# The first input products split by halves of the features, and a modulation part folded later

## The diff under test

In the first layer the parts are loaded, multiplied and folded in the order shift 0, scale 0, shift 1, scale 1, so that the first half of the features has its scales after two parts. The weights of the first slot are loaded in halves of the features instead of halves of the columns, one behind each pair of parts. The first four column tiles have a bank each; their products over the first four feature tiles stand before the last parts, and those over the other four after them. The second half of the features is copied out unscaled and scaled in place. Products that nobody reads (`unread`) are put into the first waits. The constants are loaded in two pieces, the layer vectors after one part, and the slot of the queries ahead of the small weights. In both layers `mod6` stands between `q0` and `q1`, and `mod7` with the sums 7 and 8 behind `cT`; in the experts the first hidden tile is split ahead of the next weights. `next_rows(0)` and its fold move some banks later.

```diff
+FIRST_CHUNKS = (0, 2, 1, 3)
...
-        p = [("fst0", "b"), ("fst1", "b"), ("vec", "w"), ("mod0", "w"), ("mod1", "w"), ("fst2", "b")] + turned
-        p += [("mod2", "w"), ("fst3", "b"), ("mod3", "w")]
-    p += [(f"rf{j}", "a") for j in range(6)]
-    p += [("mod4", "v"), ("mod5", "v"), ("q0", "v"), ("q1", "v"), ("mod6", "v"), ("mod7", "v")]
+        p = [("fst0", "b"), ("vec", "w"), ("mod0", "w"), ("fst1", "b"), ("fT01", "a"), ("fT00", "a"), ("fT11", "v"), ("fT10", "v"),
+             ("mod1", "w"), ("rf00", "a"), ("rf01", "a"), ("fst2", "b"), ("rf10", "a"), ("rf11", "a"), ("fst3", "b"),
+             ("mod2", "w"), ("mod3", "w")]
+    p += [(f"rf{j}", "a") for j in range(2, 6)]
+    p += [("mod4", "v"), ("mod5", "v"), ("q0", "v"), ("mod6", "v"), ("q1", "v")]
...
+                    c0 = 512 * FIRST_CHUNKS[j]
+                    sp.dma_start(dst, w_mod[0, 512 * h:512 * h + 512, c0:c0 + 512].rearrange("(k p) n -> p k n", p=P)
                                  ).then_inc((s_modx if j % 2 else s_modl)[h], 16)
-                if j == 1:
+                if j == 0:
                     load_vectors(0)
-            for half, sem_ in enumerate((s_first, s_slot[0])):
-                c0 = IN_SLOTS[0][0] + 256 * half
-                sp.dma_start(ring[:, 0, :, 256 * half:256 * half + 256],
-                             w_in[0, :, c0:c0 + 256].rearrange("(k p) n -> p k n", p=P)).then_inc(sem_, 16)
+                if j % 2:
+                    k0, c0 = 4 * (j // 2), IN_SLOTS[0][0]
+                    sp.dma_start(ring[:, 0, k0:k0 + 4, :], w_in[0, P * k0:P * k0 + 512, c0:c0 + 512].rearrange("(k p) n -> p k n", p=P)
+                                 ).then_inc((s_first, s_slot[0])[j // 2], 16)
+            load_in(0, 1)
             load_mod(0, FIRST)
-            load_in(0, 1)
             for h in range(2):
                 sp.wait_ge(s_modu[h], FIRST)
             load_in(0, 2)
             load_mod(0, 5)
+            sp.dma_start(cst[:, C_EARLY:C_END], table[:, C_EARLY:C_END]).then_inc(s_late, 16)
+            filled(sp, 0, "rf11")
+            load_in(0, 3)
...
+                def half_cols(b, n, c):
+
+                    for k in range(4 * c, 4 * c + 4):
+                        if c and n == 0:
+                            if k < KD - 1:
+                                pe.wait_ge(s_hv, k - 3)
+                            else:
+                                pe.wait_ge(s_ha, 1)
+                            hold()
+                        last = mm(b[:, 0:SEQ], ring[:, 0, k, n * P:(n + 1) * P], actT[:, k, :], start=k == 0, stop=k == KD - 1)
+                    return last
...
+                    first = fill(l, "fst0")
+                    unread("fT00", 5, 2 * P)
+                    first_rows(0, first, (0,))
+                    unread("fT00", 2, 2 * P)
+                    first_rows(0, first, (1,))
                     vectors()
-                    to_T()
-                else:
-                    first_rows(0), first_rows(1)
-                    vectors()
-                    mod(0), mod(1)
-                    first_rows(2)
-                    to_T()
+                    mod(0)
+                    second = fill(l, "fst1")
+                    first_rows(1, second, (0,))
+                    for t in range(TB):
+                        b = {half: fill(l, f"fT{t}{half}") for half in (1, 0)}
+                        pe.wait_ge(s_xn, t + 1)
+                        for half in (1, 0):
+                            turned(f"fT{t}{half}", b[half], t, half)
+                    first_rows(1, second, (1,))
+                    mod(1)
+                    unread("fst2", 4, 2 * P)
+                    emptied(l, "fT00"), emptied(l, "fT10")
+                    pe.wait_ge(s_first, 16)
+                    opened = [fill(l, "rf00")]
+                    half_cols(opened[0], 0, 0)
+                    opened.append(fill(l, "rf01"))
+                    half_cols(opened[1], 1, 0)
+                    first_rows(2, fill(l, "fst2"))
+                    for n in (2, 3):
+                        opened.append(fill(l, f"rf1{n - 2}"))
+                        half_cols(opened[n], n, 0)
+                    first_rows(3, fill(l, "fst3"))
                     mod(2)
-                    first_rows(3)
                     mod(3)
-                for name in (("hT10", "hT11") if l else ("fT01", "fT11")):
-                    emptied(l, name)
+                    unread("rf4", 2, 2 * P)
+                    pe.wait_ge(s_slot[0], 16)
+                    for n in range(4):
+                        done(f"rf{n // 2}{n % 2}", half_cols(opened[n], n, 1))
...
-                tok("q0", 0, 0, 384, 0), tok("q1", 0, 0, 384, 1)
-                mod(6), mod(7)
+                tok("q0", 0, 0, 384, 0)
+                mod(6)
+                tok("q1", 0, 0, 384, 1)
+                pe.wait_ge(s_late, 16)
...
                 done("cT", cols(b, SEQ, 1, 0))
+                mod(7)
...
+                    first_sums(0)
+                    free(A(actT[:, 4:8, 0:P], take("fT01")[:].rearrange("p (k t) -> p k t", k=4), ACT.Copy))
+                    first_sums(1)
+                    turned_scaled("fT00", 0)
+                    first_sums(2), first_sums(3)
+                    drained(act, l, "fT01"), drained(act, l, "fT11")
+                    act.wait_ge(s_am, 2)
+                    A(actT[:, 7], actT[:, 7], ACT.Identity, scale=amod[:, 7:8], bias=modc[:, 7:8]).then_inc(s_ha, 1)
...
+                    if n == 1:
+                        both(hidden_high, 0, s_hTs)
...
-                    mod_out(2 + half)
-                    drained(dve, l, f"mod{2 + half}")
+                    mod_out(2 * half), mod_out(2 * half + 1)
...
+                    free(v.tensor_copy(actT[:, 4:8, P:2 * P], take("fT11")[:].rearrange("p (k t) -> p k t", k=4)))
+                    first_scales(0)
+                    b = take("fT10")
+                    for k in range(4):
+                        ins = scaled(actT[:, k, P:2 * P], b[:, k * P:(k + 1) * P], k)
                     free(ins)
+                    first_scales(1)
+                    drained(dve, l, "fT01"), drained(dve, l, "fT11")
+                    for k in range(4, KD - 1):
+                        scaled(actT[:, k], actT[:, k], k).then_inc(s_hv, 1)
...
+                mod_out(4), mod_out(5)
+                rope_q(0), mod_out(6)
+                rope_q(1)
                 if not l:
                     mod_sum(d, l, 7)
-                mod_out(4), mod_out(5)
-                rope_q(0), rope_q(1)
-                mod_out(6), mod_out(7)
-                mod_sum(d, l, 8)
...
+                mod_out(7)
+                mod_sum(d, l, 8)
...
+                    if n == 1:
+                        both(hidden_low, 0, (s_hTl,))
...
```

More of the change, by code:

```diff
@@ L55 @@
 FIRST = 4
+FIRST_CHUNKS = (0, 2, 1, 3)
 C_IDENT, C_CAUSAL, C_BLK, C_ONES = 0, 128, 384, 512
-C_STRICT, C_INCL, C_LEVEL, C_ID64 = 640, 704, 768, 1152
-C_RESET, C_CBIAS, C_C01, C_LT, C_GT, C_INV, C_FOLD, C_END = 1216, 1472, 1502, 1532, 1548, 1564, 1596, 1612
+C_INV, C_EARLY = 640, 672
+C_STRICT, C_INCL, C_LEVEL, C_ID64 = 672, 736, 800, 1184
+C_RESET, C_CBIAS, C_C01, C_LT, C_GT, C_FOLD, C_END = 1248, 1504, 1534, 1564, 1580, 1596, 1612
 V_MOD, V_NMIX, V_NFFN, V_MU, V_W0, V_A0, V_KK, V_KA, V_RK = 0, 32, 40, 48, 59, 62, 65, 68, 71
@@ L67, in bank_plan @@
 def bank_plan(l):
-    turned = [((f"hT{t}{half}", "av"[half]) if l else (f"fT{t}{half}", "av"[t])) for t in range(TB) for half in range(2)]
     if l:
-        p = [("vec", "w")] + turned
-    else:
-        p = [("fst0", "b"), ("fst1", "b"), ("vec", "w"), ("mod0", "w"), ("mod1", "w"), ("fst2", "b")] + turned
-        p += [("mod2", "w"), ("fst3", "b"), ("mod3", "w")]
-    p += [(f"rf{j}", "a") for j in range(6)]
-    p += [("mod4", "v"), ("mod5", "v"), ("q0", "v"), ("q1", "v"), ("mod6", "v"), ("mod7", "v")]
+        p = [("vec", "w")] + [(f"hT{t}{half}", "av"[half]) for t in range(TB) for half in range(2)]
+        p += [("rf0", "a"), ("rf1", "a")]
+    else:
+        p = [("fst0", "b"), ("vec", "w"), ("mod0", "w"), ("fst1", "b"), ("fT01", "a"), ("fT00", "a"), ("fT11", "v"), ("fT10", "v"),
[3 more added lines that the diff above has]
+    p += [("mod4", "v"), ("mod5", "v"), ("q0", "v"), ("mod6", "v"), ("q1", "v")]
     ahead = l < DEPTH - 1
@@ L83, in fold_of @@
         return [(f"fold{j}", "v")] if ahead else []
-    p += [("lw0", "a"), ("lw1", "a"), ("la0", "a"), ("la1", "a"), ("lg0", "a"), ("lg1", "a"), ("kn", "v"), ("cT", "a"),
+    p += [("lw0", "a"), ("lw1", "a"), ("la0", "a"), ("la1", "a"), ("lg0", "a"), ("lg1", "a"), ("kn", "v"), ("cT", "a"), ("mod7", "v"),
           ("kb0", "v"), ("kb1", "v"), ("k0", "v"), ("mod8", "v"), ("mod9", "v"), ("k1", "v"), ("g0", "v"), ("ch", "v"),
@@ L89, in bank_plan @@
           ("rowb0", "a"), ("rowb1", "a"), ("rowk0", "a"), ("rowk1", "a"), ("mod10", "v"), ("mod11", "v")]
-    p += rows_of(0) + [("qk2", "a"), ("qk3", "a"), ("qk4", "a")] + fold_of(0)
```

(145 more changed lines are left out.)

## The computation

```python
c_act = jax.nn.silu(c)
for l in range(2):
    mod = (c_act @ w_mod[l] + b_mod[l])[:, None, :]          # 1024 x 6144 weights
    sh1, sc1, g1, sh2, sc2, g2 = jnp.split(mod, 6, axis=-1)
    h = rms_norm(x, norm_mix[l]) * (1 + sc1) + sh1
    proj = h @ w_in[l]                                        # queries, keys, values, rfeat
    o_nsa, o_moba, o_rwkv = mixers(proj)                      # sparse and block attention, RWKV-7
    x = x + g1 * (mix(o_nsa, o_moba, o_rwkv) @ w_out[l])
    h2 = rms_norm(x, norm_ffn[l]) * (1 + sc2) + sh2
    x = x + g2 * moe_ffn(h2)                                  # 16 experts, top 2 of one group
out = rms_norm(x, norm_final)
```

## The kernel as it stood

| what | value |
|---|---|
| median of 3 runs | 874.72 us (874.01 to 878.08) |
| profiled execution | 879.89 us, span 878.1 us |
| TensorE matmul busy | 815.7 us, 93% of the span |
| VectorE busy | 655.4 us, 75% |
| ScalarE busy | 380.1 us, 43% |
| read from memory | 194.44 MB, 223 GB/s over the span |
| 20 to 35 us | DMA share 1.05 to 1.09, 357 to 386 GB/s |
| 35 to 40 us | TensorE busy 1.85 of 5 us, DMA 369 GB/s |
| 40 to 45 us | granted clock 0.66 |
| 80 to 90 us | TensorE busy 7.66 of 10 us, granted clock 0.83 |

### Its profile

How to read it: one execution, slowest core, us unless ns; L and a number is a source line. 1 busy time by engine, 2 the same in 40 slices (tenths; PEclk the granted TensorE clock), 3 DMA queues, 4 the chain that set the end, 5 groups by cost and what they waited for, 6 DMA issues and landing times. The chain is left out here.

```text
span 878.1 us, 15932 instructions
## 1 busy us (share of the span) xinstructions
PE 815.7 (93%) x5981; PEld 607.8 (69%) x5981; DVE 655.4 (75%) x1297; ACT 380.1 (43%) x682; POOL 62.1 (7%) x73
## 2 busy tenths in 40 slices
PE   3898999899999899999998999999999999999995
PEld 0586765579864577777777867568985476787774
DVE  2256887566555889999977769685557589999977
ACT  2201201144334577787822021115533376878762
POOL 0000230130000000000000014123000000000000
PEclk9999999799999999999999999999999999999998
DMA  8999975931023479999888949380000519999961
GB/s 311 376 310 334 320 258 191 307 109 69 3 98 107 180 244 359 358 357 362 288 284 251 329 167 336 117 292 3 4 2 1 191 46 321 363 351 350 361 248 49
DMA packets 135434, 197.77 MB, mean 225 GB/s; under 512 B 14272, under 2 KB 87730, under 8 KB 135346
## 3 DMA queue, kind: packets, MB, share of 16 engines
q1 hardware_dynamic: 134194, 195.50, 64.7%
q10 hardware_dynamic: 1152, 1.05, 0.5%
HBM read 194.44 MB, written 1.05 MB: 223 GB/s over the span
## 5 line engine op out<-in xcount | busy, mean ns | idle before, releaser
L2202 DVE TENSOR_TENSOR gate_up_low<-weight_ring,gate_up_high 128x1024 fp32r<-128x1024 f32 x128 | 150.4, 1218 | 8.2 <-ACT gate_up_high L1540 6.1
L1540 ACT ACTIVATE gate_up_high<-weight_ring 128x1024 fp32r<-128x1024 f32 x128 | 131.4, 1057 | 55.3 <-DMA weight_ring<-in_moe_w_up_dram 45.5
L1230 PE MATMUL bank<-gate_up_high,slot_T_high 128*128 128x512 f32 x256 | 104.2, 407 | 0.4 <-DVE slot_T_low L2319 0.3
L1231 PE MATMUL bank<-gate_up_low,slot_T_high 128*128 128x512 f32 x256 | 101.5, 396 | 0.0
L1232 PE MATMUL bank<-gate_up_high,slot_T_low 128*128 128x512 f32 x256 | 101.3, 396 | 0.0
L817 PE MATMUL bank<-activations_T,weight_ring 128*128 128x256 f32 x416 | 94.1, 389 | 4.0 <-ACT activations_T L1427 2.4
L836 PE MATMUL bank<-weight_ring,activations_T 128*128 128x384 f32 (+2 forms) x256 | 94.9, 527 | 2.3 <-DMA weight_ring<-in_w_in_dram 2.3
L817 PEld LDWEIGHTS bank<-activations_T,weight_ring 128*128 128x128 f32 x416 | 81.1, 196 | 15.8 <-issue 4.3
L836 PEld LDWEIGHTS bank<-weight_ring,activations_T 128*128 128x128 f32 x256 | 48.6, 193 | 42.7 <-issue 19.0
L2202 DVE TENSOR_TENSOR down_low<-weight_ring,down_high 128x1024 fp32r<-128x1024 f32 x64 | 75.5, 1222 | 0.3 <-DVEq L489 0.3
L1546 ACT ACTIVATE down_high<-weight_ring 128x1024 fp32r<-128x1024 f32 x64 | 67.7, 1058 | 14.7 <-DMA weight_ring<-in_moe_w_down_dram 14.7
(11 more groups left out here) (356 smaller groups left out, 1339.0 us busy)
## 6 DMA issues: line engine op xcount, KB each, us to landing
modulation_ring<-in_w_mod_dram SPq DMA_DIRECT2D x44, 1024.0 KB, 6.6
weight_ring<-in_moe_w_gate_dram SPq DMA_DIRECT2D x64, 512.0 KB, 4.8
weight_ring<-in_moe_w_up_dram SPq DMA_DIRECT2D x64, 512.0 KB, 6.0
weight_ring<-in_moe_w_down_dram SPq DMA_DIRECT2D x32, 1024.0 KB, 6.1
weight_ring<-in_w_in_dram SPq DMA_DIRECT2D x9, 2048.0 KB, 11.4
weight_ring<-in_w_out_dram SPq DMA_DIRECT2D x4, 2048.0 KB, 11.2
weight_ring<-in_w_mod_dram SPq DMA_DIRECT2D x4, 1024.0 KB, 12.1
weight_ring<-in_w_in_dram SPq DMA_DIRECT2D x2, 1608.0 KB, 9.8
```

Source lines behind the costliest of these rows:

```text
L1230: mm(out_, a_hi, b_hi, start=start, stop=False)
L1231: mm(out_, a_hi, b_lo, start=False, stop=False)
L1540: A(parts(gu_hi[j], 4 * c)[part], parts(ring[:, j], 4 * c)[part], ACT.Copy).then_inc(s_guhi[c], 1)
L2202: tt(lo, w, hi.bitcast(F32), ALU.subtract).then_inc(lo_sem, 1)
```

## On the chip

The kernel now needs 2.9% more time.

The changed kernel takes 901.59 us (median of 5 runs, 897.46 to 906.43) against 875.94 us of the kernel before on the same chip. The ratio is 1.0288, with a 95% interval of 1.0258 to 1.0317. The profiled execution has a span of 904.6 us (878.1 before). The forecast was 866 us.

A forecast was written before the change was run, and what follows sets the result against it. TensorE was taken to bound the first layer, except at its start, where loads and modulation set the pace. From 874.7 us, 5.5 us for the first layer and 3 us for the experts gave about 866 us, range 859 to 872 us.

The forecast's parts named there:

- The step that failed: First layer, sums 7 to 9: VectorE works almost without idle from 85.74 us and can win only a 3.15 us wait.
- the wait of 3.15 us for the seventh part: First layer, VectorE's wait for the seventh modulation chunk: the only time VectorE can win, 3.15 us.
- a new wait: TensorE, ahead of the fold of the eighth and ninth parts: the new wait was said to stand there; no size given.
- a gain of 5.5 us: First layer: VectorE's 3.15 us wait, 1.4 us of TensorE slack and perhaps 1 us of earlier loads, counted as 5.5 us.
- strongest case for the other side: Start: weights, copies and second scalings delay second halves, later sums keep their times, extra steps cost VectorE 2 us: 877 us.
- The head start: First layer, queries: 7.5 us of products run before the last modulation rows; with earlier query weights TensorE is some 10 us ahead.
- The experts: Experts, both layers: first hidden tile ahead of the next expert's splitting shortens the down products' waits, 3 us gained.

## Afterwards

### Why the prediction was wrong

**The main cause.** The change moves the eighth part's sum, in VectorE's list, behind the result of the fold of part 7, and that fold behind the compress tile on TensorE. VectorE therefore stands idle for 13.15 us in the first layer, with part 8 still to sum; the load of part 9 needs the space that this sum frees, and TensorE stands for 9.6 us (first layer) and 7.3 us (second) at the fold of part 9. With only the sum of part 8 put back ahead of the key norms the changed kernel took 878.83 us instead of 901.59 us; as ratios to the kernel before, 1.0015 instead of 1.0288, or 2.7%, some 24 us. The kernel before with the moved folds and sums alone took 906.71 us, 29.5 us more than the 877.19 us beside it. With both sums early and only the fold of part 7 left behind the compress tile the changed kernel took 872.6 us, so the late fold by itself costs nothing; it costs where a sum stands behind it. So the moved folds and sums are the whole loss, and they act in both layers: at the second key product the changed kernel is 13.7 us behind in the first layer, and from the queries to that product it takes 40.9 us in the second, against 33.9 us before. That product itself took 12.37 and 12.48 us, against 10.81 us before, in the first layer at a granted clock of 0.71 from 130 to 140 us. These terms give 23.9 of the 26.5 us between the two profiled executions; the rest was not located. The second layer has none of the split start. Its rows in the changed kernel, with the load queue (SPq):

```profile
524.89 5.32 PE L882 MATMUL bank<-weight_ring,activations_T 128*128 128x384 f32 x16
...
546.30 0.96 DVE L2035 TENSOR_TENSOR rwkv_features_T<-rwkv_features_T,rwkv_spare 128x768 f32<-128x768 f32 x1
...
548.86 0.16 DVE L1925 TENSOR_TENSOR modulation_T<-bank,vectors_T 128x4 f32<-128x4 f32 x1 [1.60 <-PE bank L786]
548.94 0.48 DVE L1852 TENSOR_SCALAR slot_T<-modulation_ring,silu_c 128x512 f32<-128x512 f32 x1
...
551.81 4.17 SPq L544 DMA_DIRECT2D modulation_ring<-in_w_mod_dram  x2
...
564.10 1.87 PE L786 MATMUL bank<-shape_constants,slot_T 128*128 128x1 f32 x8 [7.34 <-DVEq L1858]
```

And in the kernel before:

```profile
508.24 10.48 PE L836 MATMUL bank<-weight_ring,activations_T 128*128 128x384 f32 x32
...
520.52 0.76 DVE L1784 TENSOR_SCALAR slot_T<-modulation_ring,silu_c 128x512 f32<-128x512 f32 x1
...
542.17 10.81 PE L836 MATMUL bank<-weight_ring,activations_T 128*128 128x384 f32 x32
```

Sum 8 begins at 548.94 us, 24.1 us behind the first query product (524.89 us); before it began at 520.52 us, 12.3 us behind it (508.24 us). The Trainium skill, "Perfetto Trace Analysis", section "Tensor Engine Instruction (MATMUL, LD_WEIGHTS)", says that the queues of VectorE and ScalarE are strictly first in, first out; the trace agrees, since VectorE passed those 13.15 us with a sum that needed nothing from the fold standing behind it: with both sums early and the fold left late, the eighth sum ran at 93.69 us, 11.9 us ahead of that fold.

**The step that failed.** The prediction said that VectorE works almost without idle through the sums 7 to 9, and that the change can only gain there: the wait of 3.15 us for the seventh part. It took the end of sum 9 from the kernel before and let it come earlier. It never laid the new order of VectorE's list beside TensorE's new order. It said that a new wait would stand ahead of the folds of parts 8 and 9, which is the place, but by another mechanism: it had TensorE arrive early there, not VectorE late, and kept a gain of 5.5 us. That the place came true was luck. Measured, sum 9 ends 15 us later (130.7 against 115.7 us). The prediction's strongest case for the other side, in which the added loads, copies and scalings cost more than the start gives, kept the times of the later sums too, and stopped at 877 us.

**The late sum 7.** The prediction gave the weights of the compress tile no term. In the first layer sum 7 stands behind the second queries, the load of part 8 waits for sum 7, and the weights wait in the same queue. TensorE waited 11.7 us at the compress tile, where it had been 12.3 us ahead. Not all of that is the late sum: the weights were issued at 94.58 us, against 90.32 us with both sums early, so I estimate that some 4.3 us are; the rest is that TensorE came early for a load that took 11.8 us to land. With the eighth sum early and the seventh late the kernel took 878.83 us, with both early 872.6 us: 6.2 us.

**The head start.** That the queries would begin some 10 us earlier was right in mechanism and near in size: 8.1 us in the changed kernel (75.03 against 83.14 us), and 9.7, 7.7 and 5.6 us in the three variants of it with the same start (old order; eighth sum early; both sums early and fold late). That VectorE's sums would let only some of it through was right as well: with the old order of folds and sums the ninth sum ended 3.4 us earlier than before, with both sums early and the fold late 3.0 us earlier, near the 3.15 us wait that the prediction let VectorE win. These two kernels took 873.43 us, a ratio of 0.9945 (0.992 to 0.9969), and 872.6 us, 0.9949 (0.9921 to 0.9976): 3.8 and 4.6 us less than the kernel before. The prediction had 5.5 us for the start and 3 us for the experts, 8.5 us in all, so even without the late sums it counted about twice what came.

At the second key product of the first layer the two kernels were 0.7 and 3.9 us ahead in their traces. In the first, TensorE waited 4.5 us for sum 7, and the granted clock was then 0.50, 1.2 GHz, from 90 to 100 us, so that three groups took 19.2 us for which the second layer's rows give 12.1 us. The prediction had no term for the clock. As both executions end with the same span within 0.1 us, this wait and this clock are hardly what bounds the gain; where the first one made up its 3.2 us behind that product was not followed. The Trainium skill, "TensorE: Matmul & The Clock Gate", section "Part 1: The HAM clock gate", says that the clock is halved after idle time and given back by activity. The trace agrees on the two levels and on what came before the fall. It also shows TensorE at 0.50 with its matmul row busy for all 10 us of that window.

**The experts.** The prediction counted 3 us for the earlier first hidden tile. The longest wait of the down products fell from 1.8 to 1.1 us, but the stretch from the first expert product to the next layer's queries took 201.6 us against 201.3 us. In the other traces it took 199.4, 201.2 and 201.0 us with the earlier tile and 199.8 us without it, so no gain shows beyond this spread, and all these waits over both layers came to 6.4 us against 6.8 us. The term was nothing that can be seen. This was read from the traces and not run by itself.

### What to carry to other kernels

When an operation moves in one engine's list, lay the lists of all engines side by side and ask of each what now stands behind the wait that moved with it; an engine that is busy on average hides how much work hangs on one place in its list. A load that waits for a sum holds every load behind it, so a late consumer of one buffer delays the weights of another product. A head start in TensorE is worth only what its next producer can follow: here two kernels with starts of 5.6 and 9.7 us in their traces both gained about 4 us, and the ninth sum, which TensorE needs later, came 3.0 and 3.4 us earlier in them. Where the start of a kernel varies between executions, read it in several traces before its size is told.

### What was not expected of the hardware

A wait of 4.49 us on TensorE was followed by a window of 10 us at a granted clock of 0.50 and one at 0.73, although TensorE's matmul row was busy throughout both; against the second layer's rows the lower clock cost 7.1 us, more than the wait. A wait of 10.23 us, in the kernel with only sum 8 back, was followed by a granted clock of 1.00 from 110 to 120 us, and its product behind the wait took 5.69 us for 16 instructions, about 2 us more than the 3.70 us of the 16 ahead of it. So the length of a wait alone did not tell here how long the lower clock lasts. Nor did every fall follow a wait: in the kernel before, the granted clock was 1.00 from 94 to 98 us and 0.53 from 98 to 100 us, with the matmul row busy throughout and no wait recorded, behind 16 one-column folds; in the second layer of the kernel with the old order the same 16 folds were followed by no fall (1.00 from 515 to 525 us).
